# A decoder block's first tile: scores in two sets of banks, tile 1 transposed by DMA, weight casts reordered

**Trace summary.** The page is one execution under the profiler, slowest core; times in us unless marked ns, Lnnn a source line. Parts: engine busy times, 40 slices in busy tenths (PEclk is TensorE's granted clock), DMA queues, the critical chain, the costliest instruction groups (busy, mean ns, idle before and its releaser), DMA issues.

```text
span 1781.6 us, 25596 instructions; the slowest of 8 cores (1773.5 to 1781.6 us)
## 1 busy us (share of the span) xinstructions
PE 1588.4 (89%) x7773; PEld 729.1 (41%) x7928; DVE 761.1 (43%) x1238; ACT 572.8 (32%) x1420; POOL 543.2 (30%) x673
## 2 busy tenths in 40 slices
PE   1547998889888989897799999999999999999997
PEld 1223443434343434443344444444444444444443
DVE  2264767575857675663341321413214132141320
ACT  2144454545444554442231221312213022130220
POOL 2253665665546564542201102011020110201102
PEclk9757999999999999998999999999999999999999
DMA  9923768686755150416650201112011120111101
GB/s 176 194 74 89 95 176 121 166 130 144 142 108 153 31 160 11 143 73 218 201 160 36 83 1 71 48 38 81 1 72 48 48 71 1 72 47 48 48 1 60
DMA packets 102469, 162.13 MB, mean 91 GB/s; under 512 B 63808, under 2 KB 63936, under 8 KB 101440
## 3 DMA queue, kind: packets, MB, share of 16 engines
q1 hardware_dynamic: 99840, 132.55, 24.7%
q0 software_dynamic: 2496, 27.92, 11.3%
HBM read 125.45 MB, written 65.01 MB: 107 GB/s over the span
## 4 chain that ended last, share of the span: by engine, by line
PE 69%; DVE 11%; issue 6%; ACT 5%; DMA 4%; POOL 4%; DVEq 0%; SPq 0%; ACTq 0%; POOLq 0%
PE ps L597 12%; PE pb L611 6%; PE pa L611 6%; PE pt L597 6%; PE pv L597 6%; PE pa L610 6%; PE pb L610 6%; PE pb L509 5%; ACT prob L658 3%; PE pb L422 3%; DMA sink<-attn_sinks 3%; PE ps L451 2%; PE pa L522 2%; DVE gt L845 2%; PE pa L536 2%
## 5 line engine op out<-in xcount | busy, mean ns | idle before, releaser
L995 POOL TENSOR_SCALAR stats<-stats 128x1 f32<-128x1 f32 x128 | 34.7, 271 | 859.2 <-ACT tmp L767 726.5
L973 DVE TENSOR_TENSOR act<-rl 128x512 bf16<-128x512 f32 x256 | 190.5, 748 | 231.8 <-ACT rl L759 230.9
L509 PE MATMUL pb<-hT,wmix 128*128 128x512 bf16 x985 | 247.0, 392 | 12.7 <-DVE gt L853 9.0
L597 PE MATMUL ps<-h2T,wup 128*128 128x512 bf16 x1003 | 231.5, 381 | 10.2 <-ACT rl L759 9.1
L611 PE MATMUL pb<-wdn,act 128*128 128x512 bf16 x512 | 194.0, 379 | 1.1
L611 PE MATMUL pa<-wdn,act 128*128 128x512 bf16 x512 | 194.0, 379 | 1.1
L610 PE MATMUL pa<-wdn,act 128*128 128x512 bf16 x492 | 186.5, 379 | 0.0
L610 PE MATMUL pb<-wdn,act 128*128 128x512 bf16 x491 | 186.1, 379 | 0.0
L597 PEld LDWEIGHTS ps<-h2T,wup 128*128 128x128 bf16 x1024 | 100.5, 98 | 131.4 <-issue 11.8
L509 PEld LDWEIGHTS pb<-hT,wmix 128*128 128x128 bf16 x1024 | 95.5, 100 | 122.2 <-issue 33.0
L650 ACT ACTIVATE gt<-pb,bug 128x512 f32<-128x512 f32 x128 | 88.6, 692 | 125.9 <-PE pb L509 122.2
(11 more groups left out here) (149 smaller groups left out, 2265.4 us busy)
## 6 DMA issues: line engine op xcount, KB each, us to landing
xres<-x SPq DMA_DIRECT2D x36, 512.0 KB, 4.6
x_d<-xres SPq DMA_DIRECT2D x32, 512.0 KB, 5.6
xb<-x_d SPq DMA_DIRECT2D x32, 512.0 KB, 3.3
y<-xb SPq DMA_DIRECT2D x32, 512.0 KB, 2.6
xin<-x SPq DMA_DIRECT2D x28, 512.0 KB, 5.1
s_wup<-w_up POOLq DMA_DIRECT2D x8, 1024.0 KB, 16.0
h_d<-h2b SPq DMA_DIRECT2D x32, 256.0 KB, 3.1
s_wdn<-w_down POOLq DMA_DIRECT2D x8, 1024.0 KB, 15.5
```

Of the source, the lines that this page charges most:

```text
L509: m = pe.matmul(bank[2 + i], lhsT=wmix[:, fo, c0:c0 + 128], rhs=hT[:, t % 3, k, :], start=k == 0, stop=k == 7)
L597: m = pe.matmul(bank[4 + j % 4], lhsT=wup[:, j, k, :], rhs=h2T[:, t % 2, k, :], start=k == 0, stop=k == 7)
L973: ve.tensor_tensor(out=act[:, j, :], in0=r, in1=r, op=ALU.mult).then_inc(*inc("act", t, j))
```

**Starting point.**

| | before |
|---|---|
| median of 3 runs | 1784.63 us (1783.85 to 1785.48) |
| profiled execution | 1782.68 us, span 1781.6 us |
| TensorE busy | 1588.4 us, 89% |
| VectorE, ScalarE, GpSimd busy | 43%, 32%, 30% |
| TensorE busy, 0 to 40 us / 40 to 165 us | 3.5 / 69.8 us |
| DMA share and rate, 0 to 40 us | 0.95, 178 GB/s |
| granted clock, 100 to 160 us | 0.50 to 0.81 in windows of 5 us |

**Task.**

```python
h = _rmsnorm(x, g_mix_pre[l])
proj = jnp.einsum('bsd,de->bse', h, w_in[l]) + b_in[l]
u_pool, q, k, v, gates = jnp.split(proj, IN_SPLITS, axis=-1)
y_pool = _multiscale_pool(u_pool, w_pool[l], pool_scale[l])      # windows 2, 4, 8, 16
y_attn = _sliding_window_sink_attention(rotary(q), rotary(k), v, attn_sinks[l])   # blocks of 128, window 128
g = jax.nn.sigmoid(gates)
merged = g_pool * (y_pool @ w_branch_pool[l]) + g_attn * (y_attn @ w_branch_attn[l])
x = x + _rmsnorm(merged @ w_out[l], g_mix_post[l])
h2 = _rmsnorm(x, g_mlp_pre[l])
x = x + _rmsnorm(square(relu(h2 @ w_up[l])) @ w_down[l], g_mlp_post[l])
```

**Patch.** Six edits, all of which act on tiles 0 and 1. Tile 0's scores go to banks 4 and 5 in even half-steps and to banks 0 and 1 in odd ones. Tile 1's normalized rows go to DRAM and come back transposed by DMA, as later tiles' do, so TensorE's transposes and ScalarE's copies of tile 1 go, and its blocks 2 and 3 are normalized at half-steps 0 and 2 instead of 1 and 3. The pool input of tile 0 moves from ahead of stage -1 to behind its first scores, in banks 0 and 1. The transposes of tile 1's queries and keys move from the even half-steps to the odd ones before, and ScalarE evicts the last of tile 0 (`qk_evict(0, 3)`) behind the pool input. The cast of `w_u` is issued behind the third norm's root and the first four casts of `w_mix` behind the fourth's. The loads of `g_mix_post` and `g_mlp_pre` go behind tile 1's transfers, and the loads of tile 2's first blocks and of the first residual rows go between them.

```diff
--- before.py
+++ after.py
@@ -204,8 +204,7 @@
     pt16 = bank16(6)
-    s_prev = ps[:, :, :, 0:128].rearrange("p a b n -> p (a b) n")
-    s_cur = ps[:, :, :, 128:256].rearrange("p a b n -> p (a b) n")
+    ps_alt = pa[:, :].rearrange("p (k g n) -> p k g n", k=2, g=2)
     tmpn = gt[:].rearrange("p a b n -> p a (b n)")
@@ -249,6 +248,18 @@
+    def score_bank(a, hs):
+        return 0 if a == 0 and hs % 2 == 1 else 4
+    def score_parts(a, hs):
+        s = ps_alt if score_bank(a, hs) == 0 else ps
+        return [s[:, :, :, c:c + 128].rearrange("p a b n -> p (a b) n") for c in (0, 128)]
+    def in_bank(n, c):
+        return c % 2 if n == 0 else 4 + c % 2
     def wo_pair(t, b):
@@ -270,7 +281,7 @@
             sp.dma_start(out=h_d[rows(n, b), :], in_=htok[:, b % 2, :]).then_inc(*inc("hst%d" % (b % 2), n, b, by=16))
-            if n * 4 + b + 2 < NT * 4:
+            if n > 1 and n * 4 + b + 2 < NT * 4:
                 load_x(*divmod(n * 4 + b + 2, 4))
@@ -325,12 +336,15 @@
             load_x(1, b)
+        for b in range(4):
+            norm_out(1, b)
+            if b < 2:
+                load_x(2, b)
+            else:
+                load_res(0, b - 2)
+            norm_back(1, b)
         const(gpost[:], g_mix_post.partition_broadcast(128), "c_gains", "post")
         const(gpre2[:], g_mlp_pre.partition_broadcast(128), "c_gains")
-        load_x(2, 0)
-        load_x(2, 1)
-        load_res(0, 0)
-        load_res(0, 1)
         for t in range(-1, NT):
@@ -414,7 +428,7 @@
             take(3, "qkvp", n, b, 2)
-            pe.wait_ge(*(ge("hTc", n, b) if n < 2 else ge("ht%d" % (n % 3 * 4 + b), n, b)))
+            pe.wait_ge(*(ge("hTc", n, b) if n == 0 else ge("ht%d" % (n % 3 * 4 + b), n, b)))
             if n == 0 and b == 0:
@@ -425,7 +439,7 @@
-            h = 4 + b if n == 0 else b
+            h = 4 + b
             take(h, "hTc", n, b)
@@ -441,14 +455,14 @@
         def pool_in(n, c):
-            take(4 + c % 2, "u", n, c)
+            take(in_bank(n, c), "u", n, c)
             if c == 0:
                 for b in range(1, 4):
-                    pe.wait_ge(*(ge("hTc", n, b) if n < 2 else ge("ht%d" % (n % 3 * 4 + b), n, b)))
+                    pe.wait_ge(*(ge("hTc", n, b) if n == 0 else ge("ht%d" % (n % 3 * 4 + b), n, b)))
                 if n == 0:
...
             for k in range(8):
-                m = pe.matmul(bank[4 + c % 2], lhsT=wu[:, k, c * 128:(c + 1) * 128], rhs=hT[:, n % 3, k, :], start=k == 0, stop=k == 7)
+                m = pe.matmul(bank[in_bank(n, c)], lhsT=wu[:, k, c * 128:(c + 1) * 128], rhs=hT[:, n % 3, k, :], start=k == 0, stop=k == 7)
             m.then_inc(*inc("u_mm", n, c))
@@ -461,18 +475,20 @@
             gb = block(a, hs)
-            take(4, "ex", a, hs, 3)
-            take(5, "ex", a, hs, 3)
+            f = score_bank(a, hs)
+            take(f, "ex", a, hs, 3)
+            take(f + 1, "ex", a, hs, 3)
+            s = ps_alt if f == 0 else ps
             pe.wait_ge(*ge("qkev", a, tb, 1))
...
                     if gb > 0:
-                        m = pe.matmul(ps[:, kv, g2, :], lhsT=lhsT, rhs=kT[r0:r0 + 64, (gb - 1) * 128:(gb + 1) * 128],
+                        m = pe.matmul(s[:, kv, g2, :], lhsT=lhsT, rhs=kT[r0:r0 + 64, (gb - 1) * 128:(gb + 1) * 128],
                                       start=True, stop=True, tile_position=(r0, 0))
                     else:
-                        m = pe.matmul(ps[:, kv, g2, 128:256], lhsT=lhsT, rhs=kT[r0:r0 + 64, 0:128],
+                        m = pe.matmul(s[:, kv, g2, 128:256], lhsT=lhsT, rhs=kT[r0:r0 + 64, 0:128],
                                       start=True, stop=True, tile_position=(r0, 0))
@@ -544,8 +560,6 @@
                 qk_transposes(0, b - 1)
-        for c in range(4):
-            pool_in(0, c)
         for t in range(-1, NT):
@@ -553,8 +567,10 @@
                     gate(t, fo, 0)
-                elif fo % 2 == 0:
-                    h_transposes(1, fo // 2)
+                elif fo == 0:
+                    for c in range(4):
+                        pool_in(0, c)
+                if t < 0 and fo % 2 == 0:
                     qkv(1, fo // 2)
@@ -564,10 +580,10 @@
                     branch(t, fo, 1)
-                elif fo % 2 == 0 and fo > 0:
-                    qk_transposes(1, fo // 2 - 1)
                 if a < NT and fo > 0:
                     values(a, fo - 1)
+                if t < 0 and fo in (1, 3, 5):
+                    qk_transposes(1, fo // 2)
             if a < NT:
@@ -617,20 +633,20 @@
                 before = divmod(n * 4 + b - 2, 4)
-                sc.wait_ge(*(ge("h_tr", *before) if before[0] < 2 else ge("hst%d" % (b % 2), *before)))
+                sc.wait_ge(*(ge("h_tr", *before) if before[0] < 1 else ge("hst%d" % (b % 2), *before)))
             sc.activation(out=htok[:, b % 2, :], in_=x_buffer(n, b), func=AF.Square, scale=1.0 / 32.0,
...
             sc.wait_ge(*ge("h_tr", n, b))
-            sc.copy(out=hT[:, n, :, b * 128:(b + 1) * 128], in_=bank16(4 + b if n == 0 else b)).then_inc(*inc("hTc", n, b))
+            sc.copy(out=hT[:, n, :, b * 128:(b + 1) * 128], in_=bank16(4 + b)).then_inc(*inc("hTc", n, b))
...
                 sc.wait_ge(*ge("halo", n - 1))
-            sc.activation(out=up[:, c, 16:528], in_=bank[4 + c % 2], func=AF.Identity, bias=bug[:, c:c + 1]).then_inc(*inc("u", n, c))
+            sc.activation(out=up[:, c, 16:528], in_=bank[in_bank(n, c)], func=AF.Identity, bias=bug[:, c:c + 1]).then_inc(*inc("u", n, c))
@@ -655,7 +671,7 @@
             for j in range(4):
-                sc.activation(out=prob[:, j, :], in_=s_cur[:, j, :], func=AF.Exp, scale=0.125, bias=small(hs, NM)[:, j:j + 1],
+                sc.activation(out=prob[:, j, :], in_=score_parts(a, hs)[1][:, j, :], func=AF.Exp, scale=0.125, bias=small(hs, NM)[:, j:j + 1],
                               accum_out=small(hs, SUM)[:, j:j + 1]).then_inc(*inc("ex", a, hs, j))
@@ -714,9 +728,7 @@
                     values(a, fo - 2)
-                if t < 0 and fo % 2 == 0:
-                    copy_hT(1, fo // 2)
-                if a < NT and fo == 0:
+                if 0 < a < NT and fo == 0:
                     qk_evict(a, 3)
@@ -726,8 +738,12 @@
                     gate(t, fo, 1)
-                elif fo % 2 == 0 and fo > 0:
-                    qk_evict(1, fo // 2 - 1)
+                elif fo == 0:
+                    for c in range(4):
+                        pool_in(0, c)
+                    qk_evict(0, 3)
+                elif fo in (1, 3, 5):
+                    qk_evict(1, fo // 2)
             if a < NT:
@@ -809,6 +825,7 @@
             mask = maskp_i[:].unsqueeze(1).broadcast_to([128, 4, 128])
+            s_prev, s_cur = score_parts(a, hs)
             data = s_prev if block(a, hs) > 0 else negs[:].unsqueeze(1).broadcast_to([128, 4, 128])
@@ -984,7 +1001,7 @@
-    EARLY_NORMS = {1: (1, 2), 3: (1, 3), 5: (2, 0), 7: (2, 1)}
+    EARLY_NORMS = {0: (1, 2), 2: (1, 3), 5: (2, 0), 7: (2, 1)}
     DIFF_AT = {0: 0, 1: 1, 3: 2, 6: 3}
@@ -1073,10 +1090,12 @@
         po.memset(up[:, :, 0:16], 0.0).then_inc(*inc("halo", "zero"))
-        po.dma_start(out=wu[:], in_=w_u).then_inc(*inc("w_u", by=16))
         for b in range(4):
             root(PRE, 0, b, "presq", EPS)
-            po.dma_start(out=wmix[:, b, :], in_=w_mix[b]).then_inc(*inc("w_mix%d" % b, by=16))
+            if b == 2:
+                po.dma_start(out=wu[:], in_=w_u).then_inc(*inc("w_u", by=16))
+        for f in range(4):
+            po.dma_start(out=wmix[:, f, :], in_=w_mix[f]).then_inc(*inc("w_mix%d" % f, by=16))
         po.dma_start(out=wpool[:], in_=w_pool).then_inc(*inc("w_pool", by=16))
```

**After the run.** Run time stayed within half a per cent, up by 0.28%.

| | before | after |
|---|---|---|
| median | 1783.92 us | 1789.27 us |
| profiled execution | 1782.68 us | 1787.66 us |
| tile 0's projections end (TensorE) | 69.9 us | 49.6 us |
| first exponentials start | 90.9 us | 67.95 us |
| tile 1's first projection starts | about 84 us | 99.52 us |

The kernel became slower: the ratio of the changed kernel to the one before is 1.0028, 95% interval 1.002 to 1.0036. Ratios go by fast executions alone; in some executions of any of these kernels the cores of a die run at a lower granted clock, and the time is some per cent longer. The page's first slices show how the time is spread: TensorE has 3, 2, 4, 6 tenths where it had 1, 5, 4, 7, so it is busier in the first 45 us and idler in the second.

The account below looks back on a forecast made before the run. The first 168 us were taken as bound by a serial chain, not TensorE. Savings of 38 - 12 + 12, put at about 39 us, gave 1745 us, between 1728 and 1765.

Parts of the forecast that it names:

- The start: Tile 0's start: with mixer casts behind the four norms, about 4.4 MB comes first; projections done near 43 us, not 70.
- the 48 us wait for the small constants: Start of the chain: 48.07 us on attn_sinks, queued behind the weight casts, to go once the mixer casts move.
- The first exponentials near 52 us: Start of stage -1: first exponentials begin near 52 us instead of 89.63, 38 us saved.
- 38 us at the start: Saving from first exponentials starting near 52 us instead of 89.63, following tile 0's earlier projections.
- 12 for the moved pool input: Before the second scores: pool input's evictions and tile 1's first projection stand in that step, giving back perhaps 12 us.
- 12 in the half-steps: Half-steps of stage -1: 3.5 pairs at about 12 us each instead of 15.4 save 12 us.
- 12 us a pair of half-steps instead of 15.4: Stage -1: transposes and copy (2.3 us) go to the DMA, second banks free the scores; a pair takes about 12 us.
- The further 0.6 us a half-step credited to the second set of banks: Stage -1 half-steps: a second set of banks takes the scores out of the cycle, some 0.6 us each.
- The rope's wait: Stage -1 half-steps: the wait for the rope moves off; no separate size given.
- 3.3 us when the queues are quiet: Tile 1's stores and transposes: 3.3 us in quiet queues, now meeting the mixer casts, named as a possible spoiler.
- The forecast's bad case: Tile 1's transfers take some 30 us each during the casts, four in order, TensorE waiting for each: 1800 us; slower 0.04.

**Why the prediction was wrong.**

The forecast was 1745 us, faster; the kernel took 1789.27 us, slower by 0.28%. **The main cause: tile 1's rows now come back by a DMA transpose while the mixer weights are being cast, and there the first transpose takes 33.9 us where the forecast's rows had 3.3. That costs 23 to 25 us net (medians 1789.27 us as changed and 1764.34 with tile 1 transposed on TensorE again, ratios to the kernel before 1.0028 and 0.9899), more than the 20 us that the new order of casts brings (1763.86 us with that order alone, against 1783.58).**

**The start: right in kind, three quarters in size.** The forecast had the 48 us wait for the small constants go and tile 0's projections end near 43 us instead of 70. They ended at 49.6. With the order of casts alone the kernel took 1763.86 us, ratio 0.9889 (0.9866 to 0.9913), and every later step of stage -1 stood some 22 us earlier there: no kernel that was run carried more than this to the end.

**The first exponentials near 52 us: wrong, and the first place where the transfers show.** The row at 89.63 us that the forecast took for their start before is the load of a table; they started at 90.9. In the changed kernel they started at 67.95 us, after ScalarE had stood 12.7 us for the store of tile 1's first block, since the next norm writes the same buffer. With the casts held back until tile 1's rows had landed they started at 58.7.

**The sum without the collision.** The forecast added 38 us at the start, less 12 for the moved pool input, plus 12 in the half-steps, which is 38 and not the 39 it wrote. In the kernel with the casts held back the first exponentials came 32 us earlier than before (58.7 against 90.9), tile 1's first projection 17 (67.34 against 84.19) and the end of stage -1 25 (127.54 against 152.84): 32, less 15, plus 8. So the sum was too high by some 13 us even where no transfer collided in that stage. Part of that is this kernel's own: GpSimd issues the casts in the middle of the stage, and TensorE once waits 8.0 us behind it. A stage that ends 25 us earlier still means a faster kernel, so this error of size alone does not turn the sign.

**12 us a pair of half-steps instead of 15.4: near, but of the reasons given only one shows.** The timeline of TensorE in the changed kernel gives the starts of tile 1's last three projections:

```profile
113.12 0.61 PE L436 MATMUL pb<-wqkv,hT 128*128 128x512 bf16 x1
...
126.89 0.61 PE L436 MATMUL pb<-wqkv,hT 128*128 128x512 bf16 x1
...
139.25 0.61 PE L436 MATMUL pb<-wqkv,hT 128*128 128x512 bf16 x1
```

That is 13.1 us a pair on average. The saving of 2.3 us has the size that the forecast gave to the transposes and copies that left. The further 0.6 us a half-step credited to the second set of banks does not show: with the banks alternating and the transposes back on TensorE a pair took 15.4 us as before. The rope's wait did move off, as forecast (5.9 us before, none after), but from 40 to 175 us the waits for the normalized probabilities rose instead, from 6.2 us to 12.1. The waits before show why the banks bring nothing. From 95 to 152 us TensorE waited in the kernel before for:

```profile
PE pv L496 <- DVE ptc L829: 10.6, 5, 3.2
PE pt L440 <- POOL ropeb L1009: 5.9, 3, 2.1
PE pt L484 <- POOL pn L1047: 4.6, 3, 3.1
...
PE ps L472 <- ACT prob L658: 0.5, 1, 0.5
```

The last line is all that the shared banks cost in this stretch, 0.5 us; ahead of it the second scores alone had stood 4.0 us for the first exponentials. Later scores stood in TensorE's own order behind the values, which wait for VectorE's masked probabilities.

**The step that failed: "3.3 us when the queues are quiet", and the collision left to the unlikely cases.** The sum has no term for tile 1's transfers. The forecast named the transfers meeting the casts as what might spoil it, at 1800 us, and gave slower 4 chances in 100. But the change put both in the same stretch by construction: the casts, issued at 30 to 35 us, run until 99 us, and tile 1's rows are stored from 54.75 us. The quiet figure did not apply to this stretch, and the DMA view of before held a warning: there the six loads of the residual buffer up to 175 us, four of them issued among the first transfers, landed in a median of 29.7 us, against 4.6 over the whole run. Bytes would not have told it either, a quarter of a megabyte for the block among some 8 MB of casts. What counted were packets: in 19 us of the transpose each queue moved 367 packets, 3.17 MB of casts and 0.09 MB of the other. At that pace 1088 packets would need 56 us, an estimate; in fact the transpose landed at 99.4 us, just behind the last cast at 98.8, so what it cost was the time that the casts still had to run. With the casts cut into smaller pieces it took 18.7 us, against 37.9 with whole casts issued in the same places, and landed with casts still under way. Taking away the loads ahead of it in its own queue left it at 33.6.

**Only one transpose pays.** The forecast's bad case had all four slow and in order. Just the first was: the second went out at 100 us, when the last cast had landed, and took 3.3 us. From tile 1's first projection to the end of stage -1 the changed kernel was 11 us shorter than the one before (57.7 us against 68.7).

**Moving the casts alone does not mend it.** With the casts issued after tile 1's last transpose, stage -1 ended 30 us earlier than in the changed kernel, and the kernel still took 1783.12 us: tile 2's first transpose met the same casts, took 35.0 us, and TensorE stood still for 22.7 us, until 159.96. Whether a schedule exists that keeps both tiles' transposes clear of the casts was not tried.

**What to carry to other kernels.**

A transfer's time from a quiet stretch prices nothing in a stretch where another queue is full; look at what is in flight when the moved transfer will run, and count packets, not bytes. A DMA transpose is many small packets: beside a stream of large ones, price it at the time until that stream ends. On the critical path it belongs where no such stream runs, or the work stays on an engine that has slack there. Ahead of a second set of buffers, read how long anything waits for the first: here it was 0.5 us over three pairs of half-steps.

**What the runs showed of the hardware.**

One 128 x 1024 bf16 DMA transpose is 1088 packets under 512 B and lands in 3.1 to 6.3 us where no cast is in flight, in 33.6 to 37.9 us beside casts of whole rows, and in 18.7 to 20.5 us beside the same bytes cast in smaller pieces. Beside the casts an ordinary 256 KB store took 10.66 us, 3.75 when they were held back: the transpose suffers far more than a store of the same bytes. While both queues were full they moved packet for packet, whatever the packets carried: 367 to 367 with cast packets of 8.6 KB, 887 to 890 with 1.4 KB. In the four kernels where a transpose met whole casts it landed 0.5 to 0.6 us behind the last of them.
